# A decoder trunk on eight cores: order of loads, squares and products in the first stage

**Profiler page.** One profiled execution on the slowest core, in us unless ns is written; L12 is line 12 of the kernel. 1 busy time (PEld: TensorE's weight loads), 2 busy tenths in 40 slices (PEclk: granted clock), 3 DMA queues, 4 the chain that ended last, 5 costly groups with the idle time before them and its releaser, 6 DMA issues.

```text
span 426.9 us, 4839 instructions; the slowest of 8 cores (419.8 to 426.9 us)
## 1 busy us (share of the span) xinstructions
PE 398.2 (93%) x1882; PEld 275.4 (65%) x1882; DVE 223.3 (52%) x268; ACT 215.5 (50%) x276; POOL 47.8 (11%) x41
## 2 busy tenths in 40 slices
PE   4997999999999989999999999989999899999673
PEld 4784877888888875878888888764543444444122
DVE  1869527865537354799988987786200300000004
ACT  3855416776647564997778766783120331122001
POOL 2067000131111100000000000035240000000000
PEclk8897899999999989999999999999999999999998
DMA  8999955992232195999999999999999999999970
GB/s 174 354 329 340 330 179 190 293 319 84 100 98 100 66 362 180 284 300 317 295 272 325 337 341 336 336 324 340 332 336 335 334 340 332 339 334 325 333 227 25
DMA packets 19513, 116.31 MB, mean 272 GB/s; under 512 B 2578, under 2 KB 2979, under 8 KB 6436
## 3 DMA queue, kind: packets, MB, share of 16 engines
q1 hardware_dynamic: 18752, 114.89, 81.9%
q10 hardware_dynamic: 740, 1.12, 0.9%
HBM read 115.75 MB, written 0.26 MB: 272 GB/s over the span
## 4 chain that ended last, share of the span: by engine, by line
PE 73%; DVE 9%; DMA 7%; ACT 5%; SPq 3%; issue 2%; ACTq 1%; DVEq 0%
PE bank L1181 14%; PE bank L1183 13%; PE bank L1182 13%; PE bank L1483 13%; DMA raw<-w_out 5%; PE bank L1494 4%; PE bank L1504 4%; DVE wl L838 3%; PE bank L1315 3%; DMA raw<-w_v 2%; SPq L435 2%; ACT wh L559 2%; PE bank L1376 2%; PE bank L1308 1%; PE bank L1560 1%
## 5 line engine op out<-in xcount | busy, mean ns | idle before, releaser
L838 DVE TENSOR_TENSOR wl<-raw,wh 128x2048 fp32r<-128x2048 f32 x24 | 58.7, 2447 | 17.8 <-ACT wh L559 17.6
L559 ACT ACTIVATE wh<-raw 128x2048 fp32r<-128x2048 f32 x24 | 46.0, 1915 | 15.9 <-PE bank L1183 11.4
L1483 PE MATMUL bank<-raw,h_own 128*64 128x512 f32 x192 | 45.1, 601 | 1.2 <-DVE h_own L864 1.2
L838 DVE TENSOR_TENSOR wl<-raw,high 128x2048 fp32r<-128x2048 f32 x15 | 34.2, 2288 | 4.4 <-ACT high L559 4.4
L559 ACT ACTIVATE high<-raw 128x2048 fp32r<-128x2048 f32 x15 | 28.7, 1919 | 4.3 <-PE bank L1183 4.3
L1120 DVE TENSOR_TENSOR xT<-xT,bank 128x256 f32<-128x256 f32 x4 | 1.7, 421 | 55.3 <-PE bank L1560 55.3
L1181 PE MATMUL bank<-wl,hT 128*128 128x512 f32 x68 | 27.7, 407 | 2.0 <-DVE wl L838 2.0
L1134 DVE TENSOR_TENSOR aT<-bank,sg 128x128 f32<-128x128 f32 x11 | 3.2, 292 | 46.7 <-ACT sg L800 46.7
L1181 PE MATMUL bank<-xl,wh 128*128 128x512 f32 x64 | 26.4, 412 | 0.0
L1483 PEld LDWEIGHTS bank<-raw,h_own 128*64 128x64 f32 x192 | 12.4, 136 | 21.7 <-issue 19.5
L1183 PE MATMUL bank<-wh,hT 128*128 128x512 f32 x64 | 25.3, 396 | 0.0
(11 more groups left out here) (255 smaller groups left out, 838.3 us busy)
## 6 DMA issues: line engine op xcount, KB each, us to landing
raw<-w_in SPq DMA_DIRECT2D x30, 1024.0 KB, 17.8
raw<-w_out SPq DMA_DIRECT2D x15, 1024.0 KB, 9.4
raw<-w_su SPq DMA_DIRECT2D x7, 1024.0 KB, 13.2
raw_high<-w_in SPq DMA_DIRECT2D x6, 1024.0 KB, 10.1
raw<-w_q SPq DMA_DIRECT2D x4, 1024.0 KB, 23.2
raw<-w_k SPq DMA_DIRECT2D x4, 1024.0 KB, 29.6
raw<-w_ao SPq DMA_DIRECT2D x4, 1024.0 KB, 8.1
raw<-w_sv SPq DMA_DIRECT2D x4, 1024.0 KB, 11.0
```

The lines of the kernel that those rows point to most:

```text
L559: nc.scalar.activation(hi_of(n), raw_of(n), ACT.Copy).then_inc(w_hi, 1)
L838: nc.vector.tensor_tensor(lo_of(n), raw_of(n), hi_of(n).bitcast(F32), ALU.subtract).then_inc(w_lo, 1)
L1483: ins = nc.tensor.matmul(bank[b][side(kk % 2), :], h_own[:, kk, :], piece(raw_of(n), k), start=kk < 2, stop=kk >= KD - 2)
```

**Timings so far.**

- median of 3 runs: 430.67 us (429.77 to 430.87)
- the profiled execution's own time: 429.41 us
- its span on the slowest core (core 2): 426.9 us (cores 419.8 to 426.9)
- mean granted TensorE clock, cores: 0.974 to 0.988 of full
- PE busy: 398.2 us (93% of the span)
- DVE / ACT / POOL busy: 223.3 / 215.5 / 47.8 us
- HBM read: 115.75 MB, 272 GB/s over the span
- chain that ended last, by engine: PE 73%, DVE 9%, DMA 7%, ACT 5%

**Task.**

```python
def rms_norm(x, w):
    xf = x.astype(jnp.float32)
    y = xf * lax.rsqrt(jnp.mean(xf * xf, axis=-1, keepdims=True) + NORM_EPS)
    return (y * w.astype(jnp.float32)).astype(x.dtype)

def forgetting_attention(h, w_in, b_f, w_out):
    proj = h @ w_in
    q, k, v, f_logit = jnp.split(proj, [D_MODEL, 2 * D_MODEL, 3 * D_MODEL], axis=-1)
    ...
# layer 0
h = rms_norm(x, mixer_norm_w[0])
x = x + forgetting_attention(h, attn_w_in[0], attn_b_f[0], attn_w_out[0])
```

**Patch.**

- x is stored tile by tile, so that each 128x512 tile is one contiguous 256 KB in HBM; the quarters of items 0, 1 and the last two are stored contiguously as well, in an input of their own. All eight x tiles now alternate with the eight quarters of items 0 and 1.
- Items 2 and 3 are issued ahead of the own columns of x and the forget weights, which before stood between them.
- ScalarE squares each pair of x tiles right behind the pair; GpSimd adds a pair at a time, and last the two tiles that are left.
- VectorE splits item 3 ahead of the own columns.
- Item 2's product goes by token block rather than by feature tile, with the matmuls of the sums ahead of its third block.
- 14 rather than 8 warm matmuls on the tile of ones.

```diff
-WARM = 8
+WARM = 14
@@ SyncE
+            def inputs(k):
+                sp.dma_start(x_in[:, k, :], x_all[k]).then_inc(x_loaded[k], 16)
+
+            for k in range(KD):
+                inputs(k)
+                item_piece(k // PIECES, k % PIECES)
+            for n in LOADS[2:]:
+                if n == 4:
-            for i in range(PIECES):
-                inputs(i)
-                item_piece(0, i)
-            for i in range(PIECES, len(X_TILES)):
-                inputs(i)
-            for n in LOADS[1:]:
-                if n == 3:
                     sp.dma_start(wt[:, :, :], x_feat).then_inc(xf_loaded, 16)
...
@@ GpSimd
-            pool.wait_ge(sq_done, 4)
-            for n, half in enumerate((KD // 2, KD // 4, KD // 8)):
-                ge(pool, sq_added, n)
-                nc.gpsimd.tensor_tensor(sq[:, 0:half, :], sq[:, 0:half, :], sq[:, half:2 * half, :], ALU.add)\
+            for n in range(1, 4):
+                pool.wait_ge(sq_done, n + 1)
+                ge(pool, sq_added, n - 1)
+                nc.gpsimd.tensor_tensor(sq[:, 0:2, :], sq[:, 0:2, :], sq[:, 2 * n:2 * n + 2, :], ALU.add)\
                     .then_inc(sq_added, 1)
+            pool.wait_ge(sq_added, 3)
+            nc.gpsimd.tensor_tensor(sq[:, 0, :], sq[:, 0, :], sq[:, 1, :], ALU.add).then_inc(sq_added, 1)
@@ ScalarE
-            for i, (k0, k1) in enumerate(X_TILES):
-                act.wait_ge(x_loaded[i], 16)
-                for k in range(k0, k1):
-                    nc.scalar.activation(xh[:, k, :], x_in[:, k, :], ACT.Copy, scale=nw[:, N_ATT, k:k + 1])\
-                        .then_inc(xh_done, 1)
-                if i < PIECES:
-                    hi_piece(0, i)
-            hi(1)
-            for i in range(4):
-                nc.scalar.activation(sq[:, 2 * i:2 * i + 2, :], x_in[:, 2 * i:2 * i + 2, :], ACT.Square)\
-                    .then_inc(sq_done, 1)
+            for k in range(KD):
+                act.wait_ge(x_loaded[k], 16)
+                nc.scalar.activation(xh[:, k, :], x_in[:, k, :], ACT.Copy, scale=nw[:, N_ATT, k:k + 1])\
+                    .then_inc(xh_done, 1)
+                hi_piece(k // PIECES, k % PIECES)
+                if k % 2 == 1:
+                    nc.scalar.activation(sq[:, k - 1:k + 1, :], x_in[:, k - 1:k + 1, :], ACT.Square).then_inc(sq_done, 1)
             hi(2)
             hi(3)
@@ VectorE (the loop over x tiles alternates with the quarters of items 0 and 1 in the same way)
             lo(2)
+            lo(3)
             dve.wait_ge(xf_loaded, 16)
             weighed(wt[:, :, :], wt[:, :, :], N_ATT, 0, KD, P).then_inc(own_weighed, 1)
-            lo(3)
@@ TensorE (items 0 and 1 as before; then item 2)
+            ready(2)
+            for t in range(TT - 1):
+                if t == TT - 2:
+
+                    pe.wait_ge(consts, 4)
+                    pe.wait_ge(sq_added, 4)
+                    for u in range(TT):
+                        ins = nc.tensor.matmul(bank[7][:, u:u + 1], sq[:, 0, u * P:(u + 1) * P], ones[:, 0:1],
+                                               start=True, stop=True)
+                    ins.then_inc(summed, 1)
+                for k in range(4):
+                    values_product(1, 0, k, t)
+            pe.wait_ge(sums_read, 1)
+            for k in range(4):
+                ins = values_product(1, 0, k, TT - 1)
+            used(ins)
@@ host
-        "x_all": lay(x.T.reshape(KD, P, T).transpose(1, 0, 2)),
+        "x_all": lay(x.T.reshape(KD, P, T)),
```

More of the change, by code:

```diff
@@ L154, in dram_in @@
         return nc.dram_tensor(name, shape, F32, kind="ExternalInput").ap()
-    x_all = dram_in("x_all", (P, KD, T))
+    x_all = dram_in("x_all", (KD, P, T))
     x_tok = dram_in("x_tok", (P, D))
@@ L168, in build_program @@
     weights = {name: dram_in("w_" + name, (count, P, ITEM)) for name, count in ITEMS}
+    pieces = dram_in("w_pieces", (len(PIECED), PIECES, P, BLK))
     y_out = nc.dram_tensor("y_out", (P, KD * OWN), F32, kind="ExternalOutput").ap()
@@ L306, in build_program @@
         bank = [ctx.enter_context(nc.psum_tensor(f"bank{b}", [P, T], F32)) for b in range(8)]
-        x_loaded = [sem(f"x_loaded{i}") for i in range(6)]
+        x_loaded = [sem(f"x_loaded{k}") for k in range(KD)]
         piece_loaded = [[sem(f"piece_loaded{n}_{i}") for i in range(PIECES)] for n in PIECED]
@@ L394, in build_program @@
         LO_AT = {2: 10, 6: 11, 10: 12, 14: 13}
-        X_TILES = [(0, 1), (1, 2), (2, 3), (3, 4), (4, 6), (6, 8)]
         def loads_before(n):
@@ L434, in item_piece @@
             def item_piece(n, q):
-                sp.dma_start(piece(raw_of(n), q), piece(source(n), q))\
+                sp.dma_start(piece(raw_of(n), q), pieces[PIECED.index(n), q])\
                     .then_inc(piece_loaded[PIECED.index(n)][q], 16)
-            def inputs(i):
-                k0, k1 = X_TILES[i]
-                sp.dma_start(x_in[:, k0:k1, :], x_all[:, k0:k1, :]).then_inc(x_loaded[i], 16)
-            for i in range(PIECES):
-                inputs(i)
-                item_piece(0, i)
-            for i in range(PIECES, len(X_TILES)):
-                inputs(i)
-            for n in LOADS[1:]:
-                if n == 3:
+            def inputs(k):
[5 more added lines that the diff above has]
+                if n == 4:
                     sp.dma_start(wt[:, :, :], x_feat).then_inc(xf_loaded, 16)
@@ L867, in _ @@
             dve.wait_ge(nw_loaded, 16)
[L868 to L876, removed]
+            for k in range(KD):
+                dve.wait_ge(xh_done, k + 1)
+                nc.vector.scalar_tensor_tensor(out=xl[:, k, :], in0=x_in[:, k, :], scalar=nw[:, N_ATT, k:k + 1],
+                                               in1=xh[:, k, :].bitcast(F32), op0=ALU.mult, op1=ALU.subtract)\
+                    .then_inc(xl_done, 1)
+                lo_piece(k // PIECES, k % PIECES)
             dve.wait_ge(consts, 4)
@@ L1194, in _ @@
                 nc.tensor.matmul(bank[7][:, 0:P], ones[:, :], ones[:, :], start=True, stop=True)
[L1197 to L1234, removed]
@@ new lines, in values_product @@
+            def values_product(b, half, k, t):
+                kk, c = 4 * half + k, slice(t * P, (t + 1) * P)
+                return product(bank[4 * b + t][:, :], (xh[:, kk, c], xl[:, kk, c]), w4(FIRST["v"] + 2 * b + half, k),
+                               kk == 0, kk == KD - 1)
+            for k in range(4):
+                for a_, b_, done, parts in ((xh, hi_of(0), xh_done, w_hi), (xl, hi_of(0), xl_done, w_hi),
+                                            (xh, lo_of(0), xl_done, w_lo)):
+                    pe.wait_ge(done, k + 1)
+                    pe.wait_ge(parts, k + 1)
+                    for t in range(TT):
+                        ins = nc.tensor.matmul(bank[t][:, :], a_[:, k, t * P:(t + 1) * P], piece(b_, k),
+                                               start=k == 0 and a_ is xh and parts is w_hi, stop=False)
@@ new lines, in _ @@
+            used(ins)
+            for k in range(4):
+                pe.wait_ge(xl_done, PIECES + k + 1)
+                ready_piece(1, k)
+                for t in range(TT):
+                    ins = values_product(0, 1, k, t)
+            used(ins)
+            ready(2)
[7 more added lines that the diff above has]
+                    ins.then_inc(summed, 1)
+                for k in range(4):
+                    values_product(1, 0, k, t)
@@ L1237, in _ @@
+            pe.wait_ge(sums_read, 1)
+            for k in range(4):
+                ins = values_product(1, 0, k, TT - 1)
+            used(ins)
+            ready(3)
+            for k in range(4):
+                for t in range(TT):
+                    ins = values_product(1, 1, k, t)
+            used(ins)
             pe.wait_ge(v_act, 2)
@@ L1659 @@
     }
+    ends = [*shared["w_v"][:2], *shared["w_out1"][-2:]]
+    shared["w_pieces"] = np.ascontiguousarray(np.stack(ends).reshape(4, P, PIECES, BLK).transpose(0, 2, 1, 3))
     in_maps = []
```

**Estimate beforehand.** The prediction took TensorE, where fed, as the bound until 63.5 us, with 8.4 us lost. Gains of 5.8 us in the middle and 2.4 at the start, 8.2 to 8.4 together, gave 422.3 us, range 418.0 to 427.0.

**Outcome.** New time over old: 0.9757, so faster.

The changed kernel took 420.62 us (median, 419.17 to 421.47), the kernel before 430.77 us on the same chip (median of four executions, 429.77 to 432.23). The ratio is 0.9757 with a 95% interval of 0.9729 to 0.9784, so 10.15 us less. The experiments ran on two other chips, whose cores mostly had mean granted clocks of 0.88 to 0.94, against 0.97 to 1.00 on the first (the kernel before took 443.95 and 443.73 us there), so they are compared with runs beside them, and where some cores had a lower clock than the rest, by the spans of cores with like clocks.

What follows compares the result with a forecast made beforehand.

Steps and rivals of the forecast that it cites:

- both waits: Middle of the value products: the sums' 1.98 us wait for GpSimd and item three's 1.21 us for VectorE would go.
- the low clock behind them: TensorE's 1.2 GHz stretch until 45.18 us would go; with the slow first matmuls, low clock behind the second wait cost 2.6 us.
- the sum: TensorE's total gain in the value products: 5.8 us in the middle plus 2.4 at the start, 8.2 to 8.4 us.
- the squares come earlier: Middle: squares made with the x tiles, so GpSimd's additions end some 8 us sooner.
- the first 12 matmuls at full clock: Start of the value products: these took 5.26 us, would run mostly at full clock and gain 2.4 us.
- the six more warm matmuls: Ahead of the first product: they carry TensorE to about 7 us.
- data would land only a little sooner: First loads: with contiguous reads the first quarter should land a little sooner than before; no separate gain was given.
- the strongest way to be slower: First two items: GpSimd's additions collide with VectorE's splits, about 5 us idling and 6 low clock, 433.5 us; slower 0.04.
- a gain in the first stage carries through: End of the kernel: the 8.2 to 8.4 us reach it, since transfers issued when TensorE frees buffers start sooner.
- The stream as the sole cause: Follow-up rival, no chance given: the weight stream sets the end, so earlier contiguous first loads alone moved it.

**Why the prediction was right in the time, and what it had wrong.**

Forecast were 422.3 us in a range of 418.0 to 427.0; the changed kernel took 420.62 against 430.77 for the kernel before, 10.15 us less instead of 8.4.

**The main cause.** The value products of the first stage were held up twice, and the change removes both. Their start was late because the first x tiles and weight quarters, read with strides, came in slowly; and in the middle TensorE waited for the sums of squares. Over the eight cores they now end at 54.0 us instead of 64.7, and the mean span fell by 9.6 us. On a second chip, by the mean span of four cores with an even clock, the whole change gave 9.7 us. With the old squares, additions, sums and feature-tile order put back 6.8 of them were lost, with the strided reads and the shorter warm-up put back 5.6. So each part gives more beside the other than alone: the two losses together exceed the gain by 2.7 us. A part of that can be seen: with the old middle and the early data TensorE comes to the sums sooner, but the additions end at 34.0 to 35.2 us and it waits 2.7 to 4.3 us for them. Whether that is all of the 2.7 us was not traced.

**The middle.** The forecast was that both waits (1.98 and 1.21 us on core 2 before) and the low clock behind them would go, 5.8 us. That was right: with the new middle neither wait is left, and the granted clock in 40 to 45 us is 1.00 instead of 0.50. On core 2, from which the sum was read, the stage behind the first 12 products got 5.5 us shorter (49.1 to 43.6), and 5.9 without a new wait of 0.46 us. Elsewhere the waits were others: four of the eight cores (0, 3, 4 and 7) waited 4.9 us for GpSimd, whose additions ended there at 39.8 to 40.4 us instead of 35.9 to 36.8, and not at all for VectorE. That 5.8 us, read from one core, also comes near what the chip gave is in part luck.

The reason given, that the squares come earlier, was right in fact but not needed. The additions end at 25.1 us on core 2 instead of 35.9, 10.8 us sooner (forecast 8). But with the squares and additions put back and the token-block order kept, the kernel still took 0.9732 of the one before. GpSimd's additions then end at 34.65 us on core 0, and the 24 products of two token blocks put ahead of the sums cover that, with 0.20 us to spare. No run had the early squares without the token-block order. By the traces they would have removed the wait for GpSimd too: on core 7 item 2's products start at about 29.8 us and the additions end at 25.2. The wait for VectorE's read would be open: VectorE is free for it at 35.2 us there, and by an estimate from the same rows TensorE would need it at about 33.

**The start.** Here a step failed. The forecast gave 2.4 us to the first 12 matmuls at full clock and credited the six more warm matmuls with it, and said that data would land only a little sooner, counting nothing for that. The 2.4 us came (the first 12 took 2.89 us on core 2 instead of 5.26), but not from the warm matmuls. And on core 2 the first product starts at 6.54 us instead of 9.00, which is 2.5 us by itself and is the term that the sum lacked: the stage from first product to last went from 54.4 to 46.5 us (forecast 46.1), and these 7.9 with the 2.5 are the 10.3 us by which the stage ends sooner on core 2 (63.38 to 53.07, rounding aside). With the strided reads put back alone the first product came at 9.31 us in the mean of eight cores, against 5.93 to 6.43 for three kernels with contiguous reads on the same chip, and in 3 to 6 us the cores moved 62 to 129 GB/s where contiguous reads gave 189 to 238. Seven of the eight cores then had slow first products in spite of the 14 warm matmuls, behind 2.2 to 3.2 us of idling. With 8 warm matmuls instead of 14 and all else as changed, the time was 0.9741 of the kernel before, as good as with 14. Once data come at about 6 us there is hardly a gap to bridge (at most 1.43 us on any core, where the kernel before had 4.4 to 5.9), and only three of eight cores still had slow first products.

**Why slow first products need not cost time.** In the changed kernel TensorE waits once more, ahead of the third quarter of item 1: 1.37 to 1.47 us on five cores, 0.39 to 0.46 on three. There VectorE's splits are held up by GpSimd's additions. Core 7 of the changed kernel, VectorE first, then GpSimd (the last split is the one that TensorE waits for, until 24.20 us):

```profile
14.10 2.40 DVE L863 SCALAR_TENSOR_TENSOR xl<-x_in,nw,xh 128x512 fp32r<-128x512 f32 x1 [0.80 <-ACT xh L571]
16.41 0.68 DVE L819 TENSOR_TENSOR wl<-raw,wh 128x512 fp32r<-128x512 f32 x1
...
17.68 2.90 DVE L819 TENSOR_TENSOR wl<-raw,wh 128x512 fp32r<-128x512 f32 x1
...
21.16 2.90 DVE L819 TENSOR_TENSOR wl<-raw,wh 128x512 fp32r<-128x512 f32 x1
```

```profile
13.53 2.41 POOL L474 TENSOR_TENSOR sq<-sq 128x1024 f32<-128x1024 f32 x1 [10.34 <-ACT sq L575]
17.60 2.43 POOL L474 TENSOR_TENSOR sq<-sq 128x1024 f32<-128x1024 f32 x1 [1.66 <-ACT sq L575]
20.81 2.70 POOL L474 TENSOR_TENSOR sq<-sq 128x1024 f32<-128x1024 f32 x1 [0.79 <-ACT sq L575]
```

The same split takes 0.68 us alone and 2.90 beside an addition of 2.43 that began 0.08 us ahead of it. It ends at 20.58 us, 0.55 after the addition does, so it was held until the addition had ended. The Trainium skill, on the page SBUF — State Buffer, section Who interferes with whom, says that a VectorE instruction with two inputs in SBUF contends with a GpSimd instruction that reads SBUF, and calls the port pair that they share an exclusive lock. By that rule, the trace agrees.

With the squares and additions put behind item 1, as before the change, no split of these two items took over 0.76 us on any of eight cores and the wait was gone on all of them, so the early squares and additions are its cause. With 8 warm matmuls two of the three cores whose first products were slow had no wait there and the third 0.55 us, while the three at the same later clock whose first products were quick (cores 1, 3 and 4) waited 1.47, 1.37 and 0.45 us. The value products ended at 54.0 us in the mean on the former and at 53.9 on the latter: what the ones lost early, the others spent waiting for VectorE. The collision of additions and splits was also the strongest way to be slower in the forecast, and it is real but small: at most 1.5 us, not 11, and the clock did not fall behind it.

**That it reaches the end.** The forecast said that a gain in the first stage carries through although the transfer engines are 0.98 busy from 200 us on, since the transfers are issued as TensorE frees buffers. The mean span followed the mean end of the stage by 9.6 of 10.7 us. In the last 90 us one transfer of the weight stream holds 33.1 to 33.5 us of the chain that ended last on seven cores, where it held 35.3 to 38.4 on six cores before (19.5 and 25.4 on the other two), so the stream has not come to hold the end up more. The stream as the sole cause is out: with only the middle put back, the loads still came early and the time rose. How much a further gain of this kind would bring is open, and so is the worth of the new order of the loads (items 2 and 3 ahead of the own columns of x, the last four x tiles alternating with the quarters of item 1), since every run kept it.

**What to carry to other kernels.**

When a reduction feeds a narrow use, look for the work on TensorE that can stand between its last input and its first reader: here reordering 48 matmuls by token block was enough, and making the inputs earlier added nothing to it and cost a wait of up to 1.5 us elsewhere. Look at the first transfers by their rate in the first microseconds and not by the busy share, and lay out what is needed first in one piece. Read a wait on all cores before sizing it: the core shown by the page had the short one.

**What the runs showed of the hardware that I had not expected.**

- Rows of 2 KB at a stride of 8 or 16 KB came at 37 to 83 GB/s in 3 to 6 us on the eight cores of the kernel before (62 to 129 on another chip), contiguous 256 KB tiles at 129 to 203 (189 to 238 on the other chip), with the transfer engines 0.69 to 1.05 busy. The cause inside the memory was not shown. The Trainium skill, page DMA: Bandwidth & Descriptors, section Latency and other measured facts, tells of copies that slow down as the row pitch grows in powers of two from 512 KiB to 4 MiB, and advises padding the pitch or contiguous tiles; the strides here are far smaller, and the advice of contiguous tiles held.
- A gap of about 1.1 us ahead of the first product left the first products quick on some cores and slow on others (1.05 us: four in 1.17 us, 1.08 us: four in 2.05, in the same execution; quick again behind 1.38), so the gap's length alone does not tell.
- The granted clock of a row need not show a slow stretch: core 0 of the kernel before took 2.04 us for its first four products with a granted clock of 1.00 in 9 to 12 us, core 2 took 2.05 with 0.50.
- Another chip granted a mean of 0.81, between the two levels of 1.2 and 2.4 GHz, for long stretches (60 to 100 us on core 2 with the old squares, additions, sums and order of item 2 put back), where the chip of the main comparison granted 1.00. The kernel before took 13.2 us more there (443.95 against 430.77), more than the change gives, so only kernels run side by side can be compared.
